# First value tiles by blocks of 128 tokens, decay gate columns in a row tile: a two-block transformer on one core

**Profile.** One profiled execution on the slowest core, in us unless ns is written; L12 is line 12 of the kernel. 1 busy time (PEld: TensorE's weight loads), 2 busy tenths in 40 slices (PEclk: granted clock), 3 DMA queues, 4 the chain that ended last, 5 costly groups with the idle time before them and its releaser, 6 DMA issues.

```text
span 1768.7 us, 17385 instructions
## 1 busy us (share of the span) xinstructions
PE 1627.1 (92%) x6994; PEld 1243.7 (70%) x6994; DVE 742.2 (42%) x1250; ACT 637.3 (36%) x1168; POOL 142.7 (8%) x75
## 2 busy tenths in 40 slices
PE   4999987878899989799999999698999799999998
PEld 2787766755447878588888887576667687877886
DVE  3244432244444353422423235457763543343343
ACT  6233331244454334422222224524463532222222
POOL 1001111000002020011011010100000000000100
PEclk9998997889999999899999999898999899999999
DMA  4222232100001331222322221331110322223222
GB/s 162 64 72 95 72 119 76 48 24 24 13 1 60 107 108 60 95 95 91 103 86 95 90 84 59 120 95 48 48 32 17 110 82 83 83 90 107 90 67 76
DMA packets 38656, 134.98 MB, mean 76 GB/s; under 512 B 5152, under 2 KB 5536, under 8 KB 38320
## 3 DMA queue, kind: packets, MB, share of 16 engines
q1 hardware_dynamic: 38576, 133.88, 23.1%
HBM read 131.76 MB, written 2.10 MB: 76 GB/s over the span
## 4 chain that ended last, share of the span: by engine, by line
PE 86%; DVE 7%; ACT 5%; issue 1%; DMA 1%; POOL 0%; SPq 0%; DVEq 0%; ACTq 0%
PE bank L1010 16%; PE bank L1011 16%; PE bank L1012 16%; PE bank L1027 8%; PE bank L1029 8%; PE bank L1028 8%; PE bank L1200 2%; PE bank L1181 2%; DVE w_lo L1679 2%; ACT w_hi L1279 1%; PE bank L1251 1%; PE bank L1191 1%; PE bank L1238 1%; PE bank L1269 1%; DVE h_lo L1741 1%
## 5 line engine op out<-in xcount | busy, mean ns | idle before, releaser
L1010 PE MATMUL bank<-h_hi,w_hi 128*128 128x512 f32 (+1 forms) x1080 | 442.8, 410 | 3.2 <-issue 2.4
L1011 PE MATMUL bank<-h_hi,w_lo 128*128 128x512 f32 (+1 forms) x1080 | 436.7, 404 | 0.0
L1012 PE MATMUL bank<-h_lo,w_hi 128*128 128x512 f32 (+1 forms) x1080 | 435.7, 403 | 0.0
L1679 DVE TENSOR_TENSOR w_lo<-w_raw,w_hi 128x1024 fp32r<-128x1024 f32 (+2 forms) x191 | 253.3, 1349 | 317.3 <-ACT w_hi L1279 317.3
L1279 ACT ACTIVATE w_hi<-w_raw 128x1024 fp32r<-128x1024 f32 (+3 forms) x239 | 234.1, 1020 | 306.1 <-PE bank L1029 193.7
L1010 PEld LDWEIGHTS bank<-h_hi,w_hi 128*128 128x128 f32 (+1 forms) x1080 | 208.7, 193 | 61.8 <-issue 9.9
L1012 PEld LDWEIGHTS bank<-h_lo,w_hi 128*128 128x128 f32 (+1 forms) x1080 | 207.6, 192 | 52.9 <-issue 1.4
L1011 PEld LDWEIGHTS bank<-h_hi,w_lo 128*128 128x128 f32 (+1 forms) x1080 | 208.4, 193 | 50.3 <-issue 1.4
L2159 POOL TENSOR_TENSOR w_lo<-w_raw,w_hi 128x1024 fp32r<-128x1024 f32 (+2 forms) x48 | 115.9, 2414 | 1467.7 <-ACT w_hi L1279 1467.7
L1027 PE MATMUL bank<-w_hi,f_hi 128*128 128x512 f32 x432 | 172.1, 398 | 5.3 <-DVE x L1679 5.3
L1029 PE MATMUL bank<-w_lo,f_hi 128*128 128x512 f32 x432 | 171.3, 397 | 0.0
(11 more groups left out here) (225 smaller groups left out, 1667.5 us busy)
## 6 DMA issues: line engine op xcount, KB each, us to landing
w_raw<-in_wstream SPq DMA_DIRECT2D x224, 512.0 KB, 4.1
w_raw<-in_wstream SPq DMA_DIRECT2D x12, 256.0 KB, 2.6
x<-in_x SPq DMA_DIRECT2D x4, 512.0 KB, 7.4
w_k<-in_w_k SPq DMA_DIRECT2D x1, 2048.0 KB, 10.8
w_v<-in_w_v SPq DMA_DIRECT2D x1, 2048.0 KB, 9.6
x<-in_x SPq DMA_DIRECT2D x1, 2048.0 KB, 7.9
out<-acc SPq DMA_DIRECT2D x8, 256.0 KB, 2.0
con<-in_constants SPq DMA_DIRECT2D x1, 777.0 KB, 4.5
```

The source lines that it names most:

```text
L1010: self.nc.tensor.matmul(o, hi[:, j, cols], in_hi[:, j, :], start=(j == 0), stop=False)
L1011: self.nc.tensor.matmul(o, lo[:, j, cols], in_hi[:, j, :], start=False, stop=False)
L1012: done = self.nc.tensor.matmul(o, hi[:, j, cols], in_lo[:, j, :], start=False, stop=(j == nk - 1))
L1679: return self.nc.vector.tensor_tensor(out, a, b, op)
```

**Timings so far.**

| what | before |
|---|---|
| median of 3 runs | 1770.65 us (1770.16 to 1774.64) |
| profiled execution: time, span | 1770.45 us, 1768.7 us |
| busy: TensorE, VectorE, ScalarE, GpSimd | 92%, 42%, 36%, 8% of the span |
| mean granted clock of TensorE | 0.957 |
| TensorE's share of the chain that ended last | 86% |
| one remainder `w_lo` of 128x1024 on VectorE, mean | 1.35 us |
| first slices of the span (40 slices, PE busy tenths) | 4 9 9 9 9 8 7 8 |

**Task.**

```python
h = rms_norm(x, norm_mix_pre[l])
proj = h @ w_in[l]
(g_q, g_k, g_v, g_r, g_a, n_q, n_kc, n_vc, n_ks, n_vs, n_kw, n_vw,
 n_gate, merge_gla, merge_nsa) = jnp.split(proj, split_points, axis=-1)
o_gla = gla_mixer(g_q, g_k, g_v, g_r, g_a, ...)   # g_a: 16 decay gate columns; g_v: 1024 value columns
o_nsa = nsa_mixer(n_q, n_kc, n_vc, n_ks, n_vs, n_kw, n_vw, n_gate, ...)
mixed = sigmoid(merge_gla) * (o_gla @ w_proj_gla[l]) + sigmoid(merge_nsa) * (o_nsa @ w_proj_nsa[l])
...                                               # out projection, feed-forward, the second block
```

**Patch.** The first rows phase is rebuilt: block 0 and 1 are normalized, block 0 turned, four parts split, and from there each row tile of the first value half stands between the normalizing and turning of later blocks. The 16 gate columns join the row tile with two NSA values and the gates, and are turned on TensorE afterwards. The order of the chunks and the filling tiles in the four heads change with it. The constants are loaded in two pieces, and the loads of x and of the first weights are interleaved.

```diff
@@ -35,7 +35,7 @@
 
 
 
-FILLS = [(1, 3, 5, 7), (1, 3, 5), (1, 3, 5), (0, 2, 4, 6)]
+FILLS = [(1, 3, 6), (1, 4), (1, 4), (0, 2, 4)]
 FILL_EVERY = 5
 
 SCALED_BY_ACT = (3,)
@@ -93,9 +93,9 @@
             out.append((layer, w, row0 + a * P, min(4, nk - a), c))
 
     o = OFF1
-    by_column("gla a", "w_in", cols(o["ga"], 16))
-    for n in range(2):
-        by_row("gla v", "w_in", cols(o["gv"] + 512 * n, 512), 0, KD)
+    by_row("gla v", "w_in", cols(o["gv"], 512), 0, KD)
+    by_row("nsa v gates", "w_in", cols(o["vs"], P) + cols(o["vw"], P) + cols(o["gate"], 24) + cols(o["ga"], RANK), 0, KD)
+    by_row("gla v", "w_in", cols(o["gv"] + 512, 512), 0, KD)
 
     def gla_qk(h):
         by_column(f"gla qk {h}", "w_in", cols(o["gq"] + DK * h, DK) + cols(o["gk"] + DK * h, DK))
@@ -105,14 +105,12 @@
           for pair in ((0, 1), (2, 3))]
 
     gla_qk(0)
-    by_row("nsa v gate", "w_in", cols(o["vs"], P) + cols(o["vw"], P) + cols(o["gate"], 24), 0, KD)
+    by_column("nsa kc vc", "w_in", cols(o["kc"], P) + cols(o["vc"], P))
     gla_qk(1)
-    by_column("nsa kc vc", "w_in", cols(o["kc"], P) + cols(o["vc"], P))
-    by_column("gla r", "w_in", cols(o["gr"], 2 * P))
+    by_column("gla r", "w_in", cols(o["gr"], 4 * P))
     gla_qk(2)
-    by_column("gla r", "w_in", cols(o["gr"] + 2 * P, 2 * P))
+    by_column("gla r", "w_in", cols(o["gr"] + 4 * P, 2 * P))
     gla_qk(3)
-    by_column("gla r", "w_in", cols(o["gr"] + 4 * P, 2 * P))
     by_column("nsa ks kw", "w_in", cols(o["ks"], P) + cols(o["kw"], P))
     by_column("gla r", "w_in", cols(o["gr"] + D - 2 * P, 2 * P))
     by_column("nsa q", "w_in", nq[0])
@@ -167,8 +165,8 @@
     VEC[_name] = (NVEC, _n)
     NVEC += _n
 
-_con = [("ident", P), ("gla_mask", P), ("upper", P), ("block", P), ("before", P), ("ones", P),
-        ("eps", 2), ("dist", S), ("cmp_dist", TT * NCMP), ("cmp_mask", TT * 32),
+_con = [("ident", P), ("eps", 2), ("gla_mask", P), ("upper", P), ("block", P), ("before", P), ("ones", P),
+        ("dist", S), ("cmp_dist", TT * NCMP), ("cmp_mask", TT * 32),
         ("q_scale", REP), ("slopes", NH), ("minus_slopes", NH)]
 CON, NCON = {}, 0
 for _name, _n in _con:
...
@@ -502,12 +501,7 @@
 
     def run(self):
         self.setup()
-        for p in range(NRAW):
-            self.first_load(p)
-        for i in range(TT):
-            self.x0_squares(i)
-            self.turn_behind(0, i, None)
-        self.bring()
+        self.rows_phase()
         self.gla_phase()
         self.compression_phase()
         self.nsa_phase()
@@ -547,20 +541,41 @@
         self.gla_norm(h)
         yield
 
+    def rows_phase(self):
+
+        tiles = self.by_row("gla v", self.gv_out, KD, halves=(0,))
+        for i in range(2):
+            self.x0_scaled(i)
+        self.turn(0, 0)
+        self.bring(4)
+        self.turn(0, 1)
+        self.h_from = ("norm", 0)
+        for i in range(TT):
+            if i + 2 < TT:
+                self.x0_scaled(i + 2)
+            next(tiles)
+            if i + 2 < TT:
+                self.turn(0, i + 2)
+        finish(tiles)
+
+    def x0_scaled(self, i):
+        self.x0_squares(i)
+        self.scale(0, i, None)
+
     def gla_phase(self):
         self.gla_begin()
-        finish(self.by_column("gla a", self.ga_out, 1, width=RANK))
+        finish(self.by_row("nsa v gates", self.nv_out, KD, halves=(0,)))
+        self.a_turn()
 
         def fills():
-            yield from self.by_row("nsa v gate", self.nv_out, KD, halves=(0,))
             yield from self.by_column("nsa kc vc", self.cv_out, 2)
             yield from self.by_column("gla r", self.gr_out, KD - 2)
             yield from self.by_column("nsa ks kw", self.nk_out, 2)
 
         rest = fills()
         front = self.gla_front(0)
-        for n, _ in enumerate(self.by_row("gla v", self.gv_out, KD)):
-            if n % 2 == 0 and n < 6:
+        for n, _ in enumerate(self.by_row("gla v", self.gv_out, KD, halves=(1,))):
+            if n < 3:
                 next(front)
         finish(front)
         for h in range(GLA_H):
...
@@ -857,10 +871,16 @@
 
     def setup(self):
         k = self.k
-        self.load("got_con", k.con[:, :], k.consts)
+        first = CON["eps"][0] + CON["eps"][1]
+        self.load("got_ident", k.con[:, 0:first], k.consts[:, 0:first])
+        self.load("x0_load0", k.x0[:, 0, :], self.x_rows()[:, 0, :])
         self.load("got_vec", k.vec[:, :], k.vectors)
-        for i in range(TT):
-            self.load(f"x0_load{i}", k.x0[:, i, :], self.x_rows()[:, i, :])
+        self.load("x0_load1", k.x0[:, 1, :], self.x_rows()[:, 1, :])
+        self.part(0)
+        self.part(1)
+        self.load("x0_load2", k.x0[:, 2, :], self.x_rows()[:, 2, :])
+        self.part(2)
+        self.load("x0_load3", k.x0[:, 3, :], self.x_rows()[:, 3, :])
 
     def x_rows(self):
         return self.k.T["x"].rearrange("a (i p) d -> (a p) i d", p=P)
@@ -871,9 +891,6 @@
         source = self.k.wstream[at:at + P * size].rearrange("(p n) -> p n", p=P)
         self.load(f"raw_load{p % NRAW}", self.k.w_raw[:, p % NRAW, 0:b - a], source[:, a:b])
 
-    def first_load(self, p):
-        self.part(p)
-
     def split_part(self, p, *_):
         if p + NRAW < len(PARTS):
 
@@ -881,6 +898,9 @@
             self.part(p + NRAW)
 
     def gla_begin(self):
+        k = self.k
+        first = CON["eps"][0] + CON["eps"][1]
+        self.load("got_con", k.con[:, first:NCON], k.consts[:, first:NCON])
         self.load("load_alpha", self.k.w_alpha[0:RANK, :], self.k.T["gla_w_alpha2"][0])
 
     def load_w1_k(self):
@@ -981,11 +1001,11 @@
         _, _, _, g = src
         return k.f_hi[:, g % 2, :, :], k.f_lo[:, g % 2, :, :]
 
-    def input_ready(self, src, j):
+    def input_ready(self, src, j, i=TT - 1):
 
         if src == "h":
             if self.h_from[0] == "norm":
-                self.wait_ge("h_lo_made", TT * KD * self.h_from[1] + KD * (TT - 1) + j + 1)
+                self.wait_ge("h_lo_made", TT * KD * self.h_from[1] + KD * i + j + 1)
             elif self.h_from[0] == "mixed":
                 self.wait_ge("mx_lo_dve" if j % 2 else "mx_lo_pool", j // 2 + 1)
             else:
@@ -1022,7 +1042,7 @@
             here = CHUNKS[n][3]
             hi, lo = (a[:, n % NW, 0:here * c].rearrange("p (k c) -> p k c", k=here)[:, j % 4, :]
                       for a in (self.k.w_hi, self.k.w_lo))
-            self.input_ready(src, j)
+            self.input_ready(src, j, i)
             self.part_ready(n, j % 4)
             self.nc.tensor.matmul(o, in_hi[:, j, rows], hi, start=(j == 0), stop=False)
             self.nc.tensor.matmul(o, in_lo[:, j, rows], hi, start=False, stop=False)
@@ -1032,7 +1052,18 @@
 
 
     def setup(self):
+        self.wait_ge("got_ident", 16)
+
+    def gla_begin(self):
         self.wait_ge("got_con", 16)
+
+    def a_turn(self):
+        k = self.k
+        bank = self.take("core", "a", ("a_low_made", 1))
+        self.wait_ge("lin_act", self.by_act("nv_out", 0, TT - 1))
+        for i in range(TT):
+            m = self.nc.tensor.transpose(bank[0:RANK, P * i:P * i + P], k.a_rows[:, i, :], k.C("ident"))
+        m.then_inc(k.sem["a_turned"], 1)
 
     def turn(self, stage, i):
         k = self.k
@@ -1053,7 +1084,7 @@
         k = self.k
         bank = self.take("core", ("gate", h), ("gate_dve", 5 * h + 1))
         self.wait_ge("load_alpha", 16)
-        self.wait_ge("lin_act", self.by_act("ga_out", 0))
+        self.wait_ge("a_low_made", 1)
         self.nc.tensor.matmul(bank[:, :], k.w_alpha[0:RANK, DK * h:DK * (h + 1)], k.a_low[0:RANK, :], start=True,
                               stop=True).then_inc(k.sem["alpha_done"], 1)
 
@@ -1287,13 +1318,21 @@
     def setup(self):
         k = self.k
         self.exp_ln_tables()
+        self.wait_ge("got_ident", 16)
+        self.squares = 0
+
+    def gla_begin(self):
+        k = self.k
         self.wait_ge("got_con", 16)
         self.act(k.ident_r[:, :], k.C("ident"), ACT.Copy)
         self.act(k.upper_r[:, :], k.C("upper"), ACT.Copy)
         self.act(k.ones_r[:, :], k.C("ones"), ACT.Copy, scale=-1.0)
         self.act(k.block_r[:, :], k.C("block"), ACT.Copy).then_inc(k.sem["consts_r"], 1)
-        self.wait_ge("got_vec", 16)
-        self.squares = 0
+
+    def a_turn(self):
+        k = self.k
+        self.wait_ge("a_turned", 1)
+        self.act(k.a_low[0:RANK, :], k.banks[k.core_bank["a"]][0:RANK, :], ACT.Copy).then_inc(k.sem["a_low_made"], 1)
 
     def split_part(self, p, n, a, b, free):
         k = self.k
@@ -1345,6 +1384,7 @@
         k = self.k
         gain = ["norm_mix_pre", "norm_ffn_pre", "g_attn_2", "g_ffn_2"][stage]
         q = TT * stage + i
+        self.wait_ge("got_vec", 16)
         for half in range(2):
             bank = self.bank("turn", stage, i, half)
             self.wait_ge("turned", 2 * q + half + 1)
@@ -1376,9 +1416,6 @@
         self.wait_ge(signal, 2 * index + 1)
         self.act(to, to, ACT.Exp, scale=-1.0).then_inc(k.sem[signal], 1)
 
-    def ga_out(self, f, t):
```

(14 more changed lines are left out.)

**After the run.** The edit cost 1.7% of the run time.

The changed kernel takes 1801.5 us (median of 4 runs, 1800.6 to 1804.3) where the kernel before takes 1771.0: a ratio of 1.0172, 95% interval 1.0156 to 1.0188. It is slower by 30.6 us.

A forecast was written before the change was run, and what follows sets the result against it. The start was taken as bound by the chain making the first normalized rows; 19 us gained, TensorE resuming 2 us later than before, plus 3, 2 and 1, heads 0: 8 slower, less 1, 1777.5 us, range 1766 to 1788.

The forecast's parts named there:

- the first mechanism: At the start: the first four value tiles end 19 us ahead, then the late load of the large constants gives it back.
- The other terms: After the constants: slow restart 3 us, gate tile and transposes 2, wider matmuls 1; less 1 for overrating the chain of loads.
- The early tiles: First value half: tile 0 starts near 17 us, the four tiles end near 46, 19 us ahead.
- The wait for the constants: After tile 3: three rounds of splitting, about 16 us, then weight load and constants, some 21 us; TensorE resumes near 67.
- After the wait: Once TensorE resumes: slow pitch about 3 us, last gate tile and four transposes 2, 16 more columns in 96 matmuls 1.
- The heads: Four heads: four fills fewer cover less waiting, a few us, which a vanished stall on weights may repay; counted 0.
- The way to the other side: Constants' chain 12 us, not 21; TensorE resumes at 58: 1768 us, or 1763 with fewer stalls; faster by over 0.3%: 0.14.

**Why the prediction was wrong.**

The forecast was 1777.5 us with a range of 1766 to 1788, slower by 7; measured were 1801.5, slower by 30.6. The direction and the first mechanism were right. The sum was short by 24 us: some 19 in one term that was set to zero, the new order of the tiles in the heads, and about 6 in one that was missing, the share of GpSimd. The other terms cancel within a few microseconds.

**The main cause of the outcome.** Two things that stand behind weight parts in an engine's own order. The larger one is the new order of the tiles. It puts in front of the copy of `kd_rows` in head 3, the last of the four, a filling tile that releases four weight parts, and TensorE waits 10.1 us for that copy; the kernel before with the new order alone took 1789.1 us, 19 more than without it, and with the fills of that one head a step later 1769.6 us. The second one: SyncE loads the large constants only after it has followed the splitting of eight parts, and TensorE waits 22.8 us for them after the first value half; with that load alone moved into the setup the changed kernel took 1788.6 us, 13.0 less. The first value tiles end 18.5 us earlier, but the first head starts at 126.6 us where it started at 101.3. A changed kernel with the later fills and the early constants together was not run.

**The early tiles: right.** Forecast was a start of tile 0 near 17 and the end of the four tiles near 46; the trace has 17.38 and 47.6.

**The wait for the constants: right in mechanism and size.** The forecast counted three rounds of load, high part and remainder and then the constants, 21 us; it is 22.8 us, with two rounds on the chain and a load of 6.1 us at its end, where the forecast had 4.5 and a little more. TensorE resumes at 70.4, forecast 67. What the forecast did not say is that the wait is worth less than its length: taking it away gives 12 to 13 us, because two waits take its place, 3.0 us for the remainder of a weight part and 6.3 us for ScalarE, which is busy with the same eight parts.

**After the wait: right within 2 us.** 3 us for the slow pace and 2 us for the gate tile and its transposes were set down. From the resumption at 70.4 to the first head at 126.6 there are 56.2 us. By the profile's pace the work in it is 96 matmuls of 296 columns 0.137 apart (13.2 us), 144 of 512 columns 0.235 apart (33.8) and 1.7 us for the gates, 48.7 in all. So 7.5 us were lost. The slow pace (some 21 matmuls 0.247 apart) is 2.3 of them, an estimate, and the waits on the gate tile and on the low part made from it 0.6 and 1.3. Another 1.4 is a wait on `qkd` that the kernel before has too, and 1.9 is left without a name.

**The heads: this step failed.** Forecast was that four filling tiles fewer in the heads cost nothing on balance. The words were: "Four fills fewer in the heads cover less of their waits, a few us, which a stall on weights that vanishes may repay: I count 0." The order costs 16.5 us by the end of the heads and 19 us at the end of the kernel. It is not the number of fills: with the same number, one step later in head 3, the cost is gone (1769.6 us). It is what a fill sets off. ScalarE does its steps in the order of the program; the tile at step 0 frees chunks, so four high parts and a wait of 4 us for a load stand in front of a copy of 0.6 us that TensorE needs next. The Trainium skill says the same of the engine, in "PSUM — Partial Sum Buffer", section "Engine vs sequencer instructions": the queues of ScalarE, VectorE and GpSimd are strict FIFO. The traces agree: with four parts ahead of it the copy starts at 247.29, 9.4 us after the transposes that it reads are done, and with nothing ahead of it at 232.71. The forecast used this very rule at the start of the kernel, where ScalarE reads a tile before it splits, and did not use it in the heads. That the place of the fills in head 3 costs the time is shown by moving them; how the gain of 20 us splits into the wait of 10.1 us, the slow pace behind it and a last fill spent too early is read from the timelines alone.

**The end: a term that was missing.** The change has one part fewer, 238 in place of 239, and every fifth one goes to GpSimd, so that from there on other parts do. A remainder of 128x1024 takes GpSimd 2.47 us and VectorE 1.39 (means in the changed kernel; the 1.35 of the table before has smaller parts in it). With nearly the old share for the parts from number 60 on (one part fewer on GpSimd than before) the changed kernel took 1795.0 us, some 6 less. "Trainium Architecture — The Big Picture" in the Trainium skill, section "The five engines, in one table", calls GpSimd two times slower than VectorE for streaming elementwise work. Here it is 1.8 times. The run shows that the share makes the late loss; by which waits is not shown, since the one that was looked at (3.9 against 2.3 us) covers 1.6 us of it.

**The way to the other side.** What was to make the change faster was a shorter chain in front of the constants, 12 us in place of 21. It did not come. What would have made the start pay is a different thing: the new start alone with the constants early took 1772.2 us, because the gate matmul waited 7.1 us for the small `w_alpha` (the weights of the decay gates), issued behind the same parts, and with that load early too it took 1765.7 us, 0.3% less than the kernel before.

**The sum by the traces.** When `pe_t` is loaded, right after the heads, the change is 26.5 us behind. The order alone is 16.5 us behind there, and the late constants account for 13.2. The difference, 3.2 us gained, is what is left for the new start; it is no measurement of its own. The remaining 4.7 us come later, and the share of GpSimd covers them (5.0 us at the first output store). The whole times add up too. By the ratios the order costs 18.6 us, the late constants 12.0 and the share 5.8, and the new start with both of its loads early gains 5.5: 30.9 in all, where 30.6 were measured. Each of these terms is known to 2 to 5 us only, so that they meet this closely is partly luck.

**What to carry to other kernels.**

A step that loads or splits ahead is not free where it stands: list, for each engine, what its own program order puts between a buffer coming free and the next short instruction that the bottleneck waits for, and put the short one first. A load that is needed early is issued early, before the engine that issues it begins to follow a ring of buffers; small ones cost time as well (here 32 KB cost 6.4 us and 712 KB 13.0). When tiles are moved, look at which of them releases buffers, and at whatever goes by the number of a part; both move with them.

**What the runs showed of the hardware.**

After short waits TensorE can go at half pace for several microseconds. In the kernel before with the new order alone it stood for 1.68 us before 216.6, waiting for the states. The next matmuls of 512 columns start 0.43 us apart until 222.1 and 0.235 apart from there on. The granted clock is 1.00 up to 215 us and 0.50 from 216 to 222: the lower of the two levels (1.2 and 2.4 GHz). It fell inside the wait, and in the 2 us ahead of the wait the engine had only eight matmuls of 64 columns. In the new start alone a wait of 1.30 us before the gate columns at 48.6 left the clock at 1.00, with matmuls of 512 columns on either side. In the wait of 7.1 us before 67 it was 1.00 until 64 us and 0.50 from 65 until about 75.

So a wait on the path costs more than its length: in the last head 10.1 us of waiting, taken away, gave 19.4 us by the head's end, though part of this is cover that the later fills gave.
